# Moving a decoder layer's output projection from one segment behind to two, split in two places

## What was changed

The tiles of segment k-2, no longer of k-1, are projected in segment k: two between the pool's block of `w_in` and the pool's products, the others behind the gate's block. Segment 1 projects none; the three tiles of segment 3 follow behind those of segment 2 after the last segment, ahead of the up-projection. The sums, squares, roots and normalizations of the two early tiles move to between the parts of the recurrence on VectorE, around the pool's outputs and ahead of the gates' tanh on ScalarE, and between the products of the gate on the pool engine. SyncE's transfers follow the same order. The numbering of the PSUM banks follows TensorE's order, below in the pool engine's, TensorE's, ScalarE's, VectorE's and SyncE's part.

```diff
+    def o_of(k):
+
+        return O_OF[k - 2] if k >= 2 else ()
+
     def left_of(k):
 
-        return O_OF[k - 2][-2:] if k >= 2 else ()
+        return O_OF[k - 3][-1:] if k >= 3 else ()
+
+    def now_of(k):
+
+        return o_of(k) if k == NSEG - 1 else o_of(k)[:-1]
...
                         half_sums(k, P_ORD[:3])
-                        for j in left[1:]:
+                        for j in left_of(k):
                             rstd2(j)
+                        for c in range(2):
+                            mix(k - 1, c)
+                        for j in now[:1]:
+                            rstd2(j)
+                        mix(k - 1, 2)
+                        for j in now[1:2]:
+                            rstd2(j)
+                        mix(k - 1, 3)
                         for j in n1[2:]:
                             rstd1(j)
-                        for c in range(4):
-                            mix(k - 1, c)
                     squares(k)
-                    for j in (o[:-1] if k < NSEG - 1 else o):
+                    for j in now[2:]:
                         rstd2(j)
-                    if k == 2:
+                    if k == 3:
...
-                for c in range(4):
+                o = O_OF[NSEG - 2]
+                rstd2(o[0])
+                for c in range(2):
                     mix(NSEG - 1, c)
+                rstd2(o[1])
+                for c in range(2, 4):
+                    mix(NSEG - 1, c)
+                rstd2(o[2])
                 state_terms()
...
                     for c in P_ORD:
                         w_in_mm(k, 4 + c)
+                    for j in o[:2]:
+                        w_out_mm(k - 2, j)
                     for c in P_ORD:
                         pool_mm(k, c)
                     gates_mm(k)
                     for i in range(8, 12):
                         w_in_mm(k, i)
-                    w_out_mm(k - 1, o[0])
-                    w_out_mm(k - 1, o[1])
-                    w_out_mm(k - 1, o[2])
-                    if len(o) == 4:
-                        w_out_mm(k - 1, o[3])
-
-                left, o = left_of(NSEG), O_OF[NSEG - 1]
+                    for j in o[2:]:
+                        w_out_mm(k - 2, j)
+                for j in O_OF[NSEG - 2]:
+                    w_out_mm(NSEG - 2, j)
+
+                o = O_OF[NSEG - 1]
                 up_mm(0, 1)
                 up_mm(1, 1)
                 w_out_mm(NSEG - 1, o[0])
...
-                    for j in left[1:]:
+                    for j in left_of(k):
                         n2_sq(j)
                     for c in P_ORD:
                         zp_out(k, c)
...
                         root(0)
                     for j in n1[2:]:
                         n1_sq(j)
+                    for j in now[:1]:
+                        n2_sq(j)
                     for c in P_ORD:
                         pool_out(k, c)
+                    for j in now[1:2]:
+                        n2_sq(j)
                     gates(k)
                     for c in range(4):
                         gz_out(k, c)
                     decay(k)
-                    n2_sq(o[0])
+                    for j in now[2:3]:
+                        n2_sq(j)
                     root(k)
-                    n2_sq(o[1])
-                    if k == NSEG - 1 or len(o) == 4:
-                        n2_sq(o[2])
+                    for j in now[3:]:
+                        n2_sq(j)
                     if k + 2 < NSEG:
                         for j in N1_OF[k + 2][:2]:
                             n1_sq(j)
-
-                left, o = left_of(NSEG), O_OF[NSEG - 1]
+                for j in O_OF[NSEG - 2]:
+                    n2_sq(j)
+
+                o = O_OF[NSEG - 1]
                 up_id(0, 1, 0)
...
                         recurrence(k - 1, (0, 1))
-                        for j in left[1:]:
+                        for j in left_of(k):
                             n2_xn(j)
-                        recurrence(k - 1, (2, 3))
+                        for j in o[:1]:
+                            x1_add(j)
+                        recurrence(k - 1, (2,))
+                        for j in o[1:2]:
+                            x1_add(j)
+                        recurrence(k - 1, (3,))
+                        for j in now[:2]:
+                            n2_xn(j)
                         f1(k)
                         for j in n1[2:]:
                             n1_xn(j)
-                        x1_add(o[0])
-                        x1_add(o[1])
-                        n2_xn(o[0])
-                        if k == NSEG - 1:
-                            recurrence(k, (0, 1))
-                        x1_add(o[2])
-                        n2_xn(o[1])
-                        if k == NSEG - 1:
-                            recurrence(k, (2, 3))
-                        if k == NSEG - 1 or len(o) == 4:
-                            n2_xn(o[2])
-                        if len(o) == 4:
-                            x1_add(o[3])
+                        for j in o[2:]:
+                            x1_add(j)
+                            if j in now:
+                                n2_xn(j)
                     if k + 2 < NSEG:
                         for j in N1_OF[k + 2][:2]:
                             n1_xn(j)
+                o = O_OF[NSEG - 2]
+                x1_add(o[0])
+                recurrence(NSEG - 1, (0, 1))
+                x1_add(o[1])
+                n2_xn(o[0])
+                recurrence(NSEG - 1, (2, 3))
+                x1_add(o[2])
+                n2_xn(o[1])
+                n2_xn(o[2])
...
+                def to_h(j):
+                    turn_n2(j)
+                    if j + 3 < NTILES:
+                        load_xb(j + 3)
...
+                    for j in left_of(k):
+                        to_h(j)
+                    for j in o[:2]:
+                        spill_x1(j)
+                    for j in now[:2]:
+                        to_h(j)
```

More of the change, by code:

```diff
@@ L248, in build_program @@
         n1 = N1_OF[k + 1] if k + 1 < NSEG else ()
-        o = O_OF[k - 1] if k > 0 else ()
-        left = left_of(k)
+        o = o_of(k)
         number_zx(k)
@@ L264, in build_program @@
         number_zp(k, P_ORD)
+        for j in o[:2]:
+            number_wout(j)
         number_pool(k)
@@ L267, in build_program @@
         number_zg(k, range(4))
-        number_wout(o[0])
-        number_wout(o[1])
-        number_wout(o[2])
-        if len(o) == 4:
-            number_wout(o[3])
-    left, o = left_of(NSEG), O_OF[NSEG - 1]
+        for j in o[2:]:
+            number_wout(j)
+    for j in O_OF[NSEG - 2]:
+        number_wout(j)
+    o = O_OF[NSEG - 1]
     number_up(0, 1)
@@ L480, in _ @@
                     load_xb(j)
-                for k in range(NSEG + 1):
+                def to_h(j):
+                    turn_n2(j)
+                    if j + 3 < NTILES:
+                        load_xb(j + 3)
+                for k in range(NSEG):
                     n1 = N1_OF[k + 1] if 0 < k < NSEG - 1 else ()
                     ahead = N1_OF[k + 2] if k + 2 < NSEG else ()
-                    o = O_OF[k - 1] if k > 0 else ()
-                    left = left_of(k)[1:] if 2 <= k < NSEG else ()
+                    o = o_of(k)
+                    now = now_of(k)
                     for j in n1[:2]:
@@ L489, in _ @@
                         load_xa(j)
-                    for j in left:
-                        turn_n2(j)
-                        load_xb(j + 3)
+                    for j in left_of(k):
[4 more added lines that the diff above has]
+                        to_h(j)
                     for j in n1[2:]:
@@ L502, in _ @@
                         e.dma_start(out=hc.rearrange("p a b c -> p (a b c)"), in_=stffn_d[:, :]).then_inc(s["in_stffn"], 16)
-                    for j in o:
+                    for j in o[2:]:
                         spill_x1(j)
[L505 to L509, removed]
+                        if j in now:
+                            to_h(j)
+                for j in O_OF[NSEG - 2] + O_OF[NSEG - 1]:
+                    spill_x1(j)
+                    to_h(j)
                 q.wait_ge(s["p_olc"], 4)
```

## What the kernel has to compute

```python
h = rmsnorm(x, norm1_g)
z = h @ w_in                          # 1024 -> 512 (zx) + 512 (zg) + 512 (zp)
xc = causal_dwconv(zx, 4 taps)
r, i = sigmoid(xc @ wa), sigmoid(xc @ wx)          # per head
a = exp(-8 * r * softplus(-lam))
hl = scan(a, sqrt(1 - a*a) * i * xc)               # h_t = a_t h_(t-1) + b_t
mixed = concat(hl * gelu(zg), pool(zp) @ pool_w * scale)   # windows 2, 4, 8, 16
x = x + mixed @ w_out                 # the output projection
u = causal_dwconv(rmsnorm(x, norm2_g) @ ffn_up, 3 taps)
x = x + (gelu(u[:3072]) * u[3072:]) @ ffn_down
y = rmsnorm(x, final_g)               # states of the convolutions, scan and pool are outputs too
```

## Baseline

| | before |
|---|---|
| median of 3 runs | 793.28 us (791.67 to 793.88) |
| profiled execution, time | 793.03 us |
| profiled execution, span of the slowest core | 791.5 us (cores 785.0 to 791.5) |
| TensorE busy | 726.0 us, 92% |
| VectorE / ScalarE / pool engine busy | 507.3 / 370.7 / 301.6 us |
| 69.00 to 114.50 us (segment 1) | TensorE busy 40.07 of 45.50, granted clock 0.92 |
| 114.50 to 159.60 us (segment 2) | 36.87 of 45.10, clock 0.89 |
| 159.60 to 204.40 us (segment 3) | 38.20 of 44.80, clock 0.96 |
| 204.40 to 236.00 us (segment 4, first part) | 25.01 of 31.60, clock 0.84 |
| 236.00 to 273.00 us | 36.64 of 37.00, clock 1.00 |

### One profiled run, no edit

How to read it: one execution, slowest core, us unless ns; L and a number is a source line. 1 busy time by engine, 2 the same in 40 slices (tenths; PEclk the granted TensorE clock), 3 DMA queues, 4 the chain that set the end, 5 groups by cost and what they waited for, 6 DMA issues and landing times.

```text
span 791.5 us, 11495 instructions; the slowest of 8 cores (785.0 to 791.5 us)
## 1 busy us (share of the span) xinstructions
PE 726.0 (92%) x3690; PEld 361.5 (46%) x3690; DVE 507.3 (64%) x760; ACT 370.7 (47%) x617; POOL 301.6 (38%) x316
## 2 busy tenths in 40 slices
PE   1778796897889999999999999999999999999995
PEld 1335342443444455555555555555555444444442
DVE  2346959686878888878878888888877042222222
ACT  3369674866565555555555555555554021101111
POOL 6046437554556545345344334344346011000000
PEclk9999898999979999999999999999999999999998
DMA  9979259562997315550551341241235833332321
GB/s 197 144 213 196 73 143 223 102 159 67 180 208 195 111 49 80 80 81 2 79 81 15 41 54 19 36 54 22 32 54 88 195 132 134 107 107 106 107 81 53
DMA packets 77212, 81.14 MB, mean 103 GB/s; under 512 B 31712, under 2 KB 61792, under 8 KB 77152
## 3 DMA queue, kind: packets, MB, share of 16 engines
q1 hardware_dynamic: 41424, 55.99, 25.6%
q0 software_dynamic: 35728, 24.42, 22.9%
HBM read 78.66 MB, written 19.32 MB: 124 GB/s over the span
## 4 chain that ended last, share of the span: by engine, by line
PE 77%; DVE 6%; DMA 5%; issue 5%; ACT 3%; POOL 2%; DVEq 0%; POOLq 0%; ACTq 0%; SPq 0%
PE ps L884 33%; PE ps L940 22%; PE ps L878 10%; PE ps L862 7%; PE ps L813 4%; DMA sb_arena<-w_in 4%; DVE sb_arena L1249 3%; ACT sb_arena L961 3%; POOL sb_arena L625 1%; DVE sb_arena L1231 1%; DVE sb_arena L1197 1%; DMA sb_xa<-xp 1%; ACT L961 1%; DMA sb_vecs<-vecs 1%; POOL sb_H L595 1%
## 5 line engine op out<-in xcount | busy, mean ns | idle before, releaser
L1329 DVE SCALAR_TENSOR_TENSOR sb_arena<-ps,sb_vecs,sb_arena 128x832 f32<-128x832 f32 (+4 forms) x384 | 284.5, 772 | 63.8 <-ACT sb_arena L961 53.7
L884 PE MATMUL ps<-sb_H,sb_xa 128*128 128x418 bf16 (+1 forms) x1536 | 274.6, 339 | 0.3 <-issue 0.3
L961 ACT ACTIVATE sb_arena<-ps,sb_vecs 128x832 f32<-128x832 f32 (+6 forms) x184 | 162.4, 892 | 167.5 <-PE ps L884 136.3
L884 PEld LDWEIGHTS ps<-sb_H,sb_xa 128*128 128x128 bf16 x1536 | 150.2, 98 | 122.8 <-issue 0.7
L650 POOL TENSOR_TENSOR sb_arena<-sb_arena 128x832 bf16<-128x832 f32 (+1 forms) x72 | 125.1, 1738 | 192.0 <-ACT sb_arena L961 156.6
L961 ACT ACTIVATE sb_arena<-sb_arena 128x832 f32<-128x832 f32 (+5 forms) x126 | 102.8, 831 | 184.7 <-DVE sb_arena L1384 157.2
L813 PE MATMUL ps<-sb_H,sb_arena 128*128 128x448 bf16 (+4 forms) x480 | 100.1, 372 | 9.2 <-ACT sb_arena L961 6.0
L562 POOL TENSOR_SCALAR sb_stats<-sb_stats 128x1 f32<-128x1 f32 x51 | 15.8, 311 | 228.1 <-ACT sb_arena L961 226.7
L878 PE MATMUL ps<-sb_H,sb_xa 128*128 128x512 bf16 x384 | 86.6, 379 | 0.0
L1384 DVE TENSOR_TENSOR sb_arena<-ps,sb_arena 128x1024 f32<-128x1024 f32 x17 | 20.8, 1223 | 92.3 <-PE ps L940 92.3
L940 PE MATMUL ps<-sb_arena 128*128 128x512 bf16 x340 | 78.9, 379 | 0.0
(11 more groups left out here) (84 smaller groups left out, 527.2 us busy)
## 6 DMA issues: line engine op xcount, KB each, us to landing
sb_xa<-ffn_up POOLq DMA_DIRECT2D x24, 512.0 KB, 7.9
x1s<-sb_arena SPq DMA_DIRECT2D x17, 512.0 KB, 5.4
sb_arena<-x1s SPq DMA_DIRECT2D x17, 512.0 KB, 4.2
y<-sb_arena SPq DMA_DIRECT2D x17, 512.0 KB, 2.9
sb_xa<-xp SPq DMA_DIRECT2D x16, 512.0 KB, 7.5
sb_arena<-xp SPq DMA_DIRECT2D x16, 512.0 KB, 5.0
sb_arena<-ffn_down POOLq DMA_DIRECT2D x5, 512.0 KB, 11.1
sb_arena<-w_in POOLq DMA_DIRECT2D x2, 1024.0 KB, 26.5
```

The costliest lines, as they stand in the source:

```text
L884: ins = e.matmul(bk[:, SLOT_AT + n0 * i:SLOT_AT + n0 * i + UP_N[i]], lhsT=wt[:, kc, :], rhs=H[:, kc, c0 + n0 * i:c0 + n0 * i + UP_N[i]], s ...
L961: return e.activation(out=out, in_=in_, func=func, **kw)
L1329: e.scalar_tensor_tensor(out=o_, in0=i_, scalar=vcol(V_FCW, a * 48 + ch), in1=o_, op0=ALU.mult, op1=ALU.add).then_inc(s["v_ut"], 1)
```

## On the chip

The kernel now needs 1.5% more time.

The changed kernel takes 805.18 us (median of 4 runs, 804.63 to 805.50), the kernel before, run beside it, 792.56 us: a ratio of 1.0154 (95% interval 1.0139 to 1.0170), 12.6 us slower, and outside the range of the prediction.

What follows compares the result with a forecast made beforehand. TensorE was taken to bound the mixer, idling where other engines' chains end late. The terms -14 + 8 + 4 + 0.5 made about -1.5 us: 791.8 us, between 784 and 800.

Steps and rivals of the forecast that it cites:

- The waits to be covered: TensorE's waits for the pool's half sums (8.4 us) and the projection's for gate products (6.1 us): both gone, about 14 us.
- Segment 1: It projects nothing: the next segment starts some 6 us earlier but owes 13.8 us of projection, a loss of 8 us.
- with one more sum of 1.23 us in each of three segments I add 4 us: The gates' tanh stands behind the second early tile's sum and square; the gate's block waits 4 us more for its banks.
- The end: Before the last segment's projection VectorE has more tiles to finish: less than 1 us, entered as 0.5.
- Its way to a slower kernel: Segment 3's normalized tiles land late and the clock falls after each new wait: some 6 us more, 798 us; slower 0.36.

## Looking back

### Why the prediction was wrong

It forecast 791.8 us, almost no change; the kernel takes 805.2 us against 792.6. Positions below are counted from TensorE's first matmul of segment 1, as means of six cores; "late" is against the kernel before, with 3.45 us added for each projected tile that is still owed. The last gate block is the gate's block of `w_in` in segment 4.

**The waits to be covered: right, but worth less than their sum.** The prediction took 14 us of TensorE's waits as gone, those for the half sums (8.4 us) and for the gate products (6.1 us). After the change 1.5 us of the first are left and nothing of the second: 13.0 us went. With the same lag and all tiles behind the gate's block the half sums are waited for again, 13.6 us on the slowest core, and that kernel is nevertheless 6.8 us faster than the changed one (798.35 us).

**Segment 1: right where it stands, wrong as a loss that stays.** The prediction took the next segment to start 6 us earlier and to owe 13.8 us, a loss of 8. It is 7.1 us earlier, a loss of 6.7. With all tiles late that loss shrinks to 0.3 us by the start of segment 4: the later segments had slack to make it up. The idle does end with the last tile's transpose, as the prediction had it, but another wait stands behind that one. With this tile normalized earlier segment 2 started at 29.1, not 38.1 us behind segment 1, and TensorE waited 11.8 us for the taps instead; the time hardly moved (ratio to the kernel before 1.0136, that of the change 1.0154).

**The step that failed: "with one more sum of 1.23 us in each of three segments I add 4 us".** This is the prediction's price for the split, two tiles ahead of the pool's products and the others behind the gate's block. It says that the gate's block would wait 10 us, not 6.0, for the banks of the gates' tanh. That wait did not grow; it is 5.4 us on the slowest core, 4.5 to 5.6 us on four others and 9.1 us on one. What the early tiles hold up stands one step ahead of it: their four PSUM banks are free only when VectorE has added the tiles, between the channels of the recurrence, and the gates' products need these banks. That makes 12.1 us of new waits in five places. Their squares stand on ScalarE ahead of the pool's outputs and of tanh: it idles up to 11.7 us ahead of one of them, though for all but the last 2.9 us of that the pool's first product was not there either.

From the start of segment 2 to the last gate block the prediction's sum is -14 + 4 = -10 us; the changed kernel went from 6.7 to 10.5 us late there, 3.8 us the other way. Against the same lag without the split, the split makes the last gate block 9.4 us late (160.6 - 6.9 for two tiles more done, against 144.3 us), the covered waits already credited. **This is the main cause of the outcome: without the split the kernel takes 798.35 us in place of 805.18.** In the changed kernel the chain of work that ended last runs through the two sums, the gates, tanh and the last gate block. With the split in the last segment alone it takes 803.75 us, and one segment seems enough for most of the loss: a lead of 6.9 us at the start of segment 4 (119.1 against 126.0) has shrunk to 1.5 us at the last gate block (159.1 against 160.6).

The Trainium skill, "PSUM — Partial Sum Buffer", section "Engine vs sequencer instructions", says that the queues of ScalarE, VectorE and GpSimd are strictly first in, first out. The trace agrees: the pool's outputs of segment 3, whose first product was there at 177.67 us, began at 181.60 us, behind a square ahead of which ScalarE had idled 11.66 us. The prediction named that order and then gave it only the length of one sum.

**Why no single wait explains it.** With the two sums moved right behind the recurrence's first channel the gates' 12.1 us of waits vanished and the time did not change (ratio 1.0148): the square behind them then waited 5.8 and 6.6 us for a transpose. With the squares alone moved behind exp the last gate block came no earlier (160.2 us). With both away it came 5.6 us earlier, and with the sums first and the squares right behind tanh 8.3. That is the mechanism shown, up to that block. In the total none of these won anything: with the squares behind exp the kernels were slower than the changed one (ratios 1.0233 and 1.0240), with them right behind tanh as fast (1.0157). In the last one the up-projection waited 10.8 us for tile 10, one of five tiles normalized behind the last gate block, and with that wait taken away too the last segment's projection started within 0.8 us of the changed kernel's: VectorE's queue ahead of the first taps held it. So in that kernel a second chain, the normalization of the last tiles, ends as late as the one through the gates does in the changed kernel; no order tried here frees both.

**The lag's own part, 5 to 6 us.** With all tiles late the kernel is 1.1 us late at the last gate block and 5.4 us at the start of the up-projection, which waits 7.3 us for tile 10, the fourth of seven tiles behind that block. So the emptied segment 1 is not what costs. Where the kernel before has three tiles behind that block and was given five, the wait is 1.5 us and the time 789.95 us, no slower than before (ratio 0.9975). So five tiles there do not cost by themselves. It points to how much is still to be normalized behind the block, which no run varied alone. How the changed kernel's 12.6 us would divide if both parts were mended at once stays open.

**The end: under 1 us was put on it, and it is 2.8.** From the start of the up-projection the changed kernel loses another 2.8 us (8.9 late there, 11.7 at the end). On the slowest core this is a wait of 3.2 us for the first taps and eight matmuls behind it that took 3.3 us, from 265.04 to 268.37 us at a granted clock of 0.50, where eight took 1.7 us before (253.75 to 255.47 us, clock 1.00).

**The range** was too narrow on the side that came. Its way to a slower kernel, tiles of segment 3 that land late, did not happen: TensorE waited for a transposed tile once in the mixer of the slowest core, in segment 2. The clock did fall somewhat, to 0.88, 0.88 and 0.92 in segments 1 to 3 from 0.92, 0.89 and 0.96 before, but TensorE's busy time over the whole kernel did not rise (725.5 against 726.0 us): the loss lies in idle time.

### What to carry to other kernels

Work that is put early to fill one engine's wait brings its followers along: here sums, squares and buffers on the engines that the next step needs, in queues that made that step wait for all of them. Price the followers by where the engine stands in its program when they come, not by their duration, and see whether the PSUM banks that they hold are wanted before they are freed. And add up waits only as far as the next place where the late engine can catch up; a position relative to a common start, with the work still owed added, tells more than the list of waits.

### What the runs showed of the hardware

A 128x1024 tile's transpose by transfer took 3.1 to 13.5 us to land (median 4.9) in the kernel before and 3.1 to 5.9 us (median 3.2) in the changed one, both from 60 to 250 us on the slowest core. There are two buffers for normalized tiles. In the kernel whose first two up-projection steps read other columns the transposes set the pace at the end of the front part: on one core ScalarE's squares of tiles 11, 12 and 13 began at 238.84, 244.49 and 250.41 us, 5.7 and 5.9 us apart, each behind 4.05 to 4.77 us of idle ended by a transfer. TensorE took 3.45 us for a tile's projection, the mean of four in a row in the kernel before (100.74 to 114.55 us).

On VectorE the same scan of 128x448 took 1.15 us at 181.10 us and 2.06 us at 174.78 us of the changed kernel's timeline. The longer one began while the pool engine multiplied two tensors of 128x448 (1.13 us from 174.77 us); that the pool engine is the reason was not tested.
